# Attention logits over all 128 rows with keys stored twice and zeros, and one semaphore for each gathered row buffer

### What is the reference?

```python
# nsa_attention, the selected and the window branch (S = 256: all blocks are selected)
logit_s = jnp.einsum('bqgrd,bgqkd->bgrqk', qf, ks) + bias_s
p_s = masked_softmax(logit_s, (rel_s >= 0)[:, :, None])
o_s = jnp.einsum('bgrqk,bgqkd->bqgrd', p_s, vs)
logit_w = jnp.einsum('bqgrd,bkgd->bgrqk', qf, kw) + bias_t[:, :, t5_bucket(rel_w)]
...
# peer_ffn, per token: 128 rows of u_tab and 128 rows of v_tab, of 2048 each
h = jax.nn.gelu(jnp.einsum('td,thkd->thk', xc, u_tab[ic]), approximate=False)
return jnp.einsum('thk,thkd->td', gc * h, v_tab[ic])
```

### Which lines change?

The normed keys are kept in two tiles: in one the upper 64 rows are zero, in the other the lower 64. The logits of a unit are then one matmul over all 128 rows and both branches: the queries' tile holds two key groups' heads, and the zeros cancel the other one. VectorE fills the zeros and copies the turned keys in four pieces for two. The attention's output tile moves to make room, so the load of the sub-keys into that place waits for the output to be split. In the expert layer each row buffer gets a semaphore of its own.

```diff
-        kTn = big[:, 9216:10240].rearrange("p (b j s) -> p b j s", b=2, j=2)
+        kz = [big[:, o:o + 1024].rearrange("p (b j s) -> p b j s", b=2, j=2) for o in (9216, 6144)]
...
-        ob = v3(big, 6144, MT, POOL_W)
+        ob = v3(big, 0, MT, POOL_W)
...
-        u_landed = [sem(f"u_landed{g}") for g in range(GROUPS)]
-        v_landed = [sem(f"v_landed{g}") for g in range(GROUPS)]
+        u_landed = [[sem(f"u_landed{g}_{b}") for b in range(EG)] for g in range(GROUPS)]
+        v_landed = [[sem(f"v_landed{g}_{b}") for b in range(EG)] for g in range(GROUPS)]
...
-            sp.wait_ge(parts_used, used(J_WOUT))
+            sp.wait_ge(o_split, 4)
             sp.dma_start(sk, a["peer_sub_keys"].rearrange("h b k d -> k (h b) d")).then_inc(sk_landed, 16)
...
+                    if n == 5 and hq == 6:
+                        V_.memset(big[0:DK, 6144:7168], 0.0)
                     if n == 7 and hq == 6:
                         dve.wait_ge(flat_ready, 8)
+                        V_.memset(big[DK:P, 9216:10240], 0.0)
                         for u in range(2):
                             k = X["kt"] + u
                             dve.wait_ge(aux_done, k + 1)
-                            V_.tensor_copy(big[:, 9216 + u * 512:9216 + u * 512 + 512], aux(k)[:, :]
-                                           ).then_inc(aux_evac[k % 4], 1)
+                            both = aux(k)[:, :].rearrange("p (j s) -> p j s", j=2)
+                            V_.tensor_copy(kz[0][0:DK, u, :, :], both[0:DK])
+                            V_.tensor_copy(kz[1][DK:P, u, :, :], both[DK:P]).then_inc(aux_evac[k % 4], 1)
...
             def dots(m, i, g):
-                dve.wait_ge(u_landed[g], 16 * EG * (m * per + 1) + i * (16 * EG))
                 for b in range(EG):
+                    dve.wait_ge(u_landed[g][b], 16 * (m * per + 1) + i * 16)
                     dot(m, g, b)
...
             def att_logits(u):
                 g, q, r, gq = att_unit(u)
-                rows = slice((g % 2) * DK, (g % 2 + 1) * DK)
                 w = P * (q + 1)
                 if u >= 2:
                     pe.wait_ge(s_ready, u - 1)
-                for b in range(2):
-                    mm = nc.tensor.matmul(banks[6 + u % 2][:, b * S:b * S + w], qTa[rows, R * (g // 2) + r, q * P:(q + 1) * P],
-                                          kTn[rows, b, g // 2, 0:w], start=True, stop=True)
-                mm.then_inc(lg_done, 1)
+                both = banks[6 + u % 2][:, :].rearrange("p (b s) -> p b s", b=2)
+                nc.tensor.matmul(both[:, :, 0:w], qTa[:, R * (g // 2) + r, q * P:(q + 1) * P],
+                                 kz[g % 2][:, :, g // 2, 0:w], start=True, stop=True).then_inc(lg_done, 1)
...
                 for g in range(GROUPS):
-                    pe.wait_ge(v_landed[g], 16 * EG * (m * per + 1) + i * (16 * EG))
                     for b in range(EG):
+                        pe.wait_ge(v_landed[g][b], 16 * (m * per + 1) + i * 16)
                         pe.wait_ge(diag_ready[g], EG * m * per + b + 1 + i * EG)
```

More of the change, by code:

```diff
@@ L475, in _ @@
             rows = a["ple_w_gate"].rearrange("(c p) n -> p c n", p=P)
-            sp.wait_ge(u_landed[GROUPS - 1], 16 * EG * MT * per)
+            for b in range(EG):
+                sp.wait_ge(u_landed[GROUPS - 1][b], 16 * MT * per)
             for q in range(4):
@@ L1589, in _ @@
                 conv(J_WQ + 3, hq)
-            dve.wait_ge(u_landed[0], 16 * EG)
+            dve.wait_ge(u_landed[0][0], 16)
             dot(0, 0, 0)
             conv(J_WQ + 3, 6)
+            dve.wait_ge(u_landed[0][1], 16)
             dot(0, 0, 1)
@@ L2270, in rows_u @@
                         in_offset=bass.IndirectOffsetOnAxis(ap=idxc[:, g * EG + b:g * EG + b + 1], axis=0),
-                    ).then_inc(u_landed[g], 16)
+                    ).then_inc(u_landed[g][b], 16)
             def rows_v(g):
@@ L2277, in rows_v @@
                         in_offset=bass.IndirectOffsetOnAxis(ap=idxc[:, g * EG + b:g * EG + b + 1], axis=0),
-                    ).then_inc(v_landed[g], 16)
+                    ).then_inc(v_landed[g][b], 16)
             def next_rows_u(g):
```

### What did one profiled run look like?

The page is one execution under the profiler, slowest core; times in us unless marked ns, Lnnn a source line. Parts: engine busy times, 40 slices in busy tenths (PEclk is TensorE's granted clock), DMA queues, the critical chain, the costliest instruction groups (busy, mean ns, idle before and its releaser), DMA issues.

```text
span 2974.6 us, 31828 instructions
## 1 busy us (share of the span) xinstructions
PE 2689.6 (90%) x12575; PEld 1924.2 (65%) x12575; DVE 1669.3 (56%) x2510; ACT 848.7 (29%) x1243; POOL 680.1 (23%) x647
## 2 busy tenths in 40 slices
PE   8999999999999999999999787877787887778789
PEld 8999899988999888887897333333333333333347
DVE  5545555544455455545567888755555555555555
ACT  5444544443344444435553000000000100000024
POOL 0000000000000000000004655565544464554510
PEclk9999999999999999999999888999998999999999
DMA  7454555555555555652358999999999999999984
GB/s 260 159 170 158 169 183 185 185 191 191 189 183 182 197 184 187 217 167 86 129 169 344 402 422 421 422 422 422 422 422 415 422 422 422 422 422 422 422 341 144
DMA packets 230159, 839.78 MB, mean 282 GB/s; under 512 B 16247, under 2 KB 24035, under 8 KB 163988
## 3 DMA queue, kind: packets, MB, share of 16 engines
q0 software_dynamic: 73728, 536.90, 43.5%
q1 hardware_dynamic: 155228, 298.44, 30.6%
q10 hardware_dynamic: 1080, 2.70, 0.2%
HBM read 835.86 MB, written 2.13 MB: 282 GB/s over the span
## 4 chain that ended last, share of the span: by engine, by line
PE 64%; DMA 21%; DVE 6%; POOL 4%; issue 3%; ACT 1%; POOLq 0%; SPq 0%; DVEq 0%; ACTq 0%
DMA vrows<-in_peer_u,idxc 18%; PE bank L2145 9%; PE bank L1692 8%; PE bank L1694 8%; PE bank L1695 8%; PE bank L1714 7%; PE bank L1718 7%; PE bank L1716 7%; DVE vrows L1541 4%; DMA big<-in_peer_u,idxc 3%; POOL idxc L2259 1%; POOL vrows L2268 1%; PE bank L2079 1%; PE bank L2081 1%; PE bank L2080 1%
## 5 line engine op out<-in xcount | busy, mean ns | idle before, releaser
L959 DVE TENSOR_TENSOR wl<-raw,wh 128x1024 fp32r<-128x1024 f32 x544 | 653.2, 1210 | 671.9 <-ACT wh L535 671.1
L535 ACT CAST wh<-raw 128x1024 fp32r<-128x1024 f32 x544 | 561.5, 1039 | 713.3 <-PE bank L1695 350.5
L1714 PE MATMUL bank<-Ah,wh 128*128 128x256 f32 x1792 | 508.4, 284 | 1.9 <-DVE wl L959 1.9
L1718 PE MATMUL bank<-Ah,wl 128*128 128x256 f32 x1792 | 507.1, 283 | 0.0
L1716 PE MATMUL bank<-Al,wh 128*128 128x256 f32 x1792 | 507.1, 283 | 0.0
L1541 DVE CUSTOM_DVE_ANT_0 big<-big,tmp 128x2048 f32<-128x2048 f32 x128 | 288.5, 2290 | 227.2 <-DMA big<-in_peer_u,idxc 227.2
L1541 DVE CUSTOM_DVE_ANT_0 vrows<-vrows,tmp 128x2048 f32<-128x2048 f32 x128 | 288.3, 2290 | 221.4 <-DMA vrows<-in_peer_u,idxc 221.2
L851 ACT ACTIVATE hgel<-hcur,rstd 128x2 f32<-128x2 f32 x128 | 37.8, 296 | 1182.2 <-DVE hcur L1541 1182.2
L1714 PEld LDWEIGHTS bank<-Ah,wh 128*128 128x128 f32 x1792 | 343.9, 192 | 2.3 <-issue 2.1
L1716 PEld LDWEIGHTS bank<-Al,wh 128*128 128x128 f32 x1792 | 344.0, 192 | 0.1
L1718 PEld LDWEIGHTS bank<-Ah,wl 128*128 128x128 f32 x1792 | 343.9, 192 | 0.0
(11 more groups left out here) (320 smaller groups left out, 3730.7 us busy)
## 6 DMA issues: line engine op xcount, KB each, us to landing
raw<-in_mlp_w SPq DMA_DIRECT2D x128, 1024.0 KB, 5.2
raw<-in_sb_w_qkv SPq DMA_DIRECT2D x48, 1024.0 KB, 5.1
raw<-in_w_in SPq DMA_DIRECT2D x28, 1024.0 KB, 5.2
raw<-in_sb_w_o SPq DMA_DIRECT2D x16, 1024.0 KB, 5.1
raw<-in_w_out SPq DMA_DIRECT2D x16, 1024.0 KB, 5.1
raw<-in_peer_w_q SPq DMA_DIRECT2D x16, 1024.0 KB, 5.1
raw<-in_ple_w_gate SPq DMA_DIRECT2D x16, 1024.0 KB, 5.2
big<-line SPq DMA_DIRECT2D x4, 768.0 KB, 8.1
```

Of the source, the lines that this page charges most:

```text
L535: nc.scalar.copy(whv[hq % 4][:, :, 0:width], raw_half[hq][:, :, 0:width]).then_inc(hi_done, 1)
L959: V_.tensor_tensor(wlv[hq % 4][:, :, 0:width], raw_half[hq][:, :, 0:width], whf[hq % 4][:, :, 0:width], ALU.subtract).then_inc(split_done, 1)
L1714: nc.tensor.matmul(o, whv[s][:, c, bs_], xh[:, kc, :], start=kc == 0 and b % 2 == 0, stop=False, skip_group_check=True)
L1718: mm = nc.tensor.matmul(o, wlv[s][:, c, bs_], xh[:, kc, :], start=False, stop=kc == KC - 1, skip_group_check=True)
```

### What were the times without the change?

| | |
|---|---|
| median of 3 runs | 2975.67 us (2974.32 to 2977.59) |
| the profiled execution | 2976.38 us, span 2974.6 us |
| TensorE busy in the span | 2689.6 us (90%) |
| VectorE busy | 1669.3 us (56%) |
| ScalarE busy | 848.7 us (29%) |
| gathered rows | 536.90 MB, 43.5% of 16 DMA engines' span |

### What was expected?

TensorE was taken to bound the second attention and the DMA queues the gather. Logits 4.5 us less 1 us for softmax gave 3.5, plus 2 at the end: 5.5 us saved, so 2970 us, 8 in 10 between 2965.5 and 2975.

### What happened to the run time?

The kernel needs nearly the same time, 0.16% less.

| | before | after |
|---|---|---|
| median of 21 runs each | 2975.68 us | 2971.18 us |
| lowest to highest | 2972.76 to 2978.85 us | 2969.69 to 2973.77 us |
| ratio | | 0.9984, 95% interval 0.9979 to 0.999 |
| the profiled execution's span | 2974.6 us | 2967.9 us |

The kernel is 4.5 us faster, and the interval allows 3.0 to 6.2 us.

What follows compares the result with a forecast made beforehand.

Steps and rivals of the forecast that it cites:

- 3.5 us in the attention: Second attention, bound by TensorE: 4.5 us saved on the logits, less 1 us where softmax becomes the wait.
- 2 us at the end: End of the gather: first dot (2.29 us) runs before the second row buffer lands, so the last sum starts some 2 us sooner.
- the price of the joined instruction: Attention logits: one weight load and one start fewer save 0.17 us and 0.11 us, each in 16 units, 4.5 us.
- The row set aside: Waits for issue ahead of the logits' weight loads, 5.5 us in 16 places: should shrink, mostly hidden, nothing added.
- The term for the softmax: Attention: 1 us taken off for places where softmax becomes the wait.
- The fills and copies: Zero fills and split copies on VectorE, in a stretch where TensorE is the bound: put at nothing.
- slow case: Fills and copies before input projection's last splits hold TensorE some 3 us; attention gives nothing: about 2979 us; slower 0.07.
- The sub-keys' load: Attention: the later load of the sub-keys still lands before they are turned; no cost counted.
- The semaphores: Gather: they change nothing while the DMA queues are full; their gain comes only at the very end.

### Why the prediction came out near, and which step of it failed

The forecast was 2970 us with a range of 2965.5 to 2975, from 3.5 us in the attention and 2 us at the end. Measured were 2971.18 us, 4.5 us less than before (3.0 to 6.2 us). In the traces the attention's stretch is 3.4 us shorter and the end 1.8 us, and ahead of the attention 1.4 us are lost, which the forecast had at nothing: 3.8 us in all, inside the interval. The sum came near in part by luck, since three of its terms were wrong and partly cancelled.

**The main cause.** The attention's logits now use all 128 rows of TensorE's array, as the matmuls on both sides of them do. With that alone, and still two matmuls a unit, the kernel took 2973.25 us against 2976.22, and the stretch from the attention to the expert sum shrank by 3.34 us, all that the whole attention part gives (3.39). A unit over 64 rows between work on 128 rows costs 0.29 us at its edges behind the projection, where no weight load runs ahead of its matmul: 1.38 us from the start of the matmul before it to the start of the one behind it, against 1.09 us over 128 rows. With the 64-row pair issued twice the second pair added only 0.86 us, what a pair over 128 rows takes, so the loss is at the edges and not in the matmuls. The Trainium skill, TensorEngine Tiling (Array Packing), section Key Properties, says that changing the tiling mode drains TensorE; this case's trace fits it, with 0.29 us for a change and the change back, but does not show what TensorE does in that time.

**The step that failed: the price of the joined instruction.** The prediction said that one weight load and one start go away in each unit, worth 0.17 us with 256 keys and 0.11 us with 128, 4.5 us in all. They cost nothing here. Joining the two matmuls over the same 64 rows left the kernel at 2975.79 us, ratio 1.0001 (0.9992 to 1.001), and a 256-key unit at 1.05 us for 1.06. Inside a unit the second load already ran under the first matmul. The price had been read off by comparing the unit over 64 rows with the row sums' matmuls over 128 rows (7.12 us for 8), so the difference in rows was taken for a difference in count.

**The row set aside.** The waits for issue ahead of the logits' weight loads, 5.5 us in 16 places before, were named by the prediction and given nothing, since most of it was taken to hide under the matmul before. They were the trace's sign of the cause: a load that starts at the same moment as its matmul, while the neighbours' loads over 128 rows start 0.2 us ahead.

**The term for the softmax was mis-sized.** One us was taken off for places where TensorE comes to wait for the softmax. It is 4.7. Summed over the 30 units among the projection's parts, the time from the start of the matmul before a unit to the start of the turn behind it fell from 33.73 to 25.63 us, by 8.1; the rest of the stretch from the first of these parts to the last matmul with the values grew from 77.06 to 81.77 us, by 4.7, so 3.4 are left. TensorE's waits for ScalarE's copies of the turned weights, from 1.0 to 6.4 us, account for a growth of that size. Two errors, a wrong cause of about half the size and a giveback nearly five times too small, left the sum of 3.5 where 3.4 was measured: that is luck.

**The fills and copies cost what was put at nothing.** The prediction gave the zero fills and the split copies nothing, because TensorE is the bound where they fall, and had as its slow case that they hold TensorE for some 3 us. They hold it for 1.4. VectorE has two fills of 0.91 us more and spends 2.75 us on four copies where two took 1.36. The second fill and the copies come ahead of a split of the input projection's weights, and the load of the next stage's weights, which waits for that split, is issued 2.49 us later (1294.31 for 1291.82). TensorE ran out of other work and waited 1.3 us for it: from the gates' matmul to that stage it is 9.93 us for 8.52. With the attention part alone it was 10.04, with two matmuls over 128 rows 10.15, and 8.52 in the kernels without the zeros. Whether all of it reaches the end no run settles: the way from there to the output projection took 47.0 us after for 48.9 before, at a mean granted clock of 0.90 for 0.86, which hides it.

**What held.** The sub-keys' load is issued 3.94 us sooner than before (1470.37 for 1474.31), which is what TensorE is ahead by, so its new wait costs nothing. The semaphores change nothing while the queues are full: the gather took 1255.2 to 1257.0 us in the six runs cut at these events, with one semaphore or two. At the end the first dot runs while the second buffer lands; the last sum starts 3.4 us behind the last u landing for 5.6, 2.2 us sooner. 1.8 of them reach the end, because the copy out of the banks then waits, for 0.5 us, behind the split of the gate weights, whose load (7.63 us in the chain of waits) has taken the place of the last sum on the path. With the semaphores alone the kernel took 2973.94 us, ratio 0.9992 (0.9983 to 1.0001): that share is shown by the trace, not settled by the time. The case in which it would end slower came in its first half, with 1.4 us for 3 ahead of the attention, and not in its second, as the attention did gain.

### What carries over to other kernels?

A matmul over half the rows that stands alone between matmuls over all rows paid at its edges here, 0.29 us a unit: look whether its weight load starts with it or ahead of it. Filling the other rows with zeros took the edges away at no cost in columns; joining it with its neighbour did not. Where the zeros are written, follow what stands behind them on that engine up to the next load: here 1.4 us were lost that way, on an engine that was 56% busy. And before a saving on the busiest engine is booked, read what the next engines in the loop have left, here the bias on VectorE and the exponential and copies on ScalarE: TensorE's waits in the loop took back 4.7 of 8.1 us.

### What did the runs show of the hardware?

- Over 64 rows and over 128 rows a pair of f32 matmuls of 256 columns takes the same 0.86 us once its loads run ahead. The Trainium skill, TensorE: Matmul & The Clock Gate, section Why this matters for your kernels, says for 32 rows that a single matmul takes as long as one over 128; here the same is seen for 64.
- One f32 matmul of 512 columns and two of 256 take the same within 0.02 us, over 64 rows (1.05 and 1.06 us) as over 128 (0.87 and 0.88 us in the chains of waits), so a second weight load under a running matmul is free here.
- The same sum of rows, 8 matmuls behind a wait of 2.78 us, took 8.56 us where the granted clock was 0.63 from 2870 to 2874 us, a mean of stretches at both of its levels (1.2 and 2.4 GHz), and 7.12 us at 1.00, the upper one: the clock differed from run to run behind the same wait, and the sum by 1.4 us with it.
